# Kept PSUM banks and reordered work at the stage borders, and GpSimd's products in the delta rule behind VectorE's scaling

## The diff under test

Only the first block has the barrier ahead of it; semaphore numbers of a stage are handed out again one block later. The MLP and the tails take all PSUM banks as one tensor that stays allocated through the next projection, and TensorE computes the first projection tiles (five after the MLP, two after the first tail) in the stage before. The chain's end takes over statistics, slopes, group scaling and gains of the mixer's first two tiles, and two more tiles of the output gate's projection. The MLP's gains go from GpSimd to VectorE, the order of its first products changes, and two sums of the first product move into it. In the delta rule GpSimd waits for `x4_ready` as well, and two empty steps stand ahead of VectorE's `scaled`. In the attention stage the opening of the delta rule stands at other places, and ScalarE squares the keys before the last eviction. The diff is cut to its core.

```diff
     def block(self):
-
-        self.nc.all_engine_barrier()
+        Phase.blocks += 1
+        if Phase.blocks == 1:
+            self.nc.all_engine_barrier()
         return self.nc.Block()
...
@@ -1001,6 +1079,12 @@
                     if i + 3 < NT:
                         state(i + 3)
                     output(i)
+                dve.wait_ge(M["const_in"], START + N_MID_CONST * DMA)
+                mid_statistics(dve, s, M, 0)
+                mid_statistics(dve, s, M, 1)
+                for n in range(2):
+                    mid_slopes(dve, s, M, n)
+                    mid_gains(dve, s, M, n)
...
+                take(STORED - 1)
+                normed = [mid_groups(act, M, n) for n in range(2)]
+                for _ in range(2):
+                    for n in range(2):
+                        next(normed[n])
+                squash(0)
+                squash(1)
...
-                gp.wait_ge(const_in, START + N_CONST * DMA)
-                for n in range(NT):
-                    gp.wait_ge(centered, START + n + 1)
-                    gp.tensor_tensor(t[n % 2][:, :], t[n % 2][:, :], rows[:, 2, :], ALU.mult).then_inc(b_ready, 1)
-                    gp.wait_ge(b_ready, START + n + 1)
-                    gp.tensor_tensor(t[n % 2][:, :], t[n % 2][:, :], rows[:, 3, :], ALU.add).then_inc(x2_ready, 1)
...
+                def gains(n):
+                    j = n % 2
+                    dve.wait_ge(centered, START + n + 1)
+                    dve.tensor_tensor(t[j][:, :], t[j][:, :], rows[:, 2, :], ALU.mult).then_inc(b_ready, 1)
+                    yield
+                    dve.wait_ge(b_ready, START + n + 1)
+                    dve.tensor_tensor(t[j][:, :], t[j][:, :], rows[:, 3, :], ALU.add).then_inc(x2_ready, 1)
+                    yield
...
                 weight_sums(0)
+                b12, b21, b22 = hT[:, LO, tok(0, 1)], hT[:, HI, tok(0, 0)], hT[:, HI, tok(0, 1)]
+                dve.tensor_tensor(b12, b22, b12, ALU.subtract)
+                dve.tensor_tensor(tsums[:, 2, :, :], b21, tsums[:, 1, :, :], ALU.subtract).then_inc(first_tsums, 1)
...
+                    product(b15[:, c1], a11, b11)
+                    product(b26[:, c1], a12, b21)
                     pe.wait_ge(summed, START + 2 * n + 1)
-                    product(b26[:, c2], s2, t2)
-                    product(b15[:, c2], s1, t1)
-                    product(b15[:, c1], a11, b11).then_inc(part, 1)
-                    product(b26[:, c1], a12, b21).then_inc(part, 1)
+                    product(b15[:, c2], s1, t1).then_inc(part, 1)
+                    product(b26[:, c2], s2, t2).then_inc(part, 1)
+                    if n == 0:
+                        pe.wait_ge(first_tsums, START + 1)
                     product(b74[:, c1], a21, b12)
                     product(b74[:, c2], a22, t4).then_inc(part, 1)
                     pe.wait_ge(summed, START + 2 * n + 2)
...
+                def win_tile(u):
+                    if u == 0:
+                        pe.wait_ge(taken_a, START + 2 * WIN_AHEAD[0])
+                        pe.wait_ge(Z["win_w"][0], START + DMA)
+                    if u in (0, 2):
+                        pe.wait_ge(pair_copied, START + 7 + u // 2)
+                    else:
+                        pe.wait_ge(pair_summed, START + {1: 22, 3: 24, 4: 23}[u])
+                    for k in range(KC):
+                        mm = pe.matmul(bk[:, u if u < 3 else u + 1, 0:win_cols], hT[:, k, u * P:(u + 1) * P], win_wt[:, k, 0:win_cols], start=k == 0, stop=k == KC - 1)
+                    if u == WIN_AHEAD[0] - 1:
+                        mm.then_inc(win_made, 1)
...
-                for n in (6, 7):
-                    turn(n, 0, TURN)
-                    turn(n, 1, B5)
+                for u in range(4):
+                    win_tile(u)
+                turn(6, 0, TURN)
+                turn(6, 1, B3)
+                win_tile(4)
+                turn(7, 0, TURN)
+                turn(7, 1, B3)
+                pe.wait_ge(win_made, START + 1)
...
@@ -2336,6 +2424,7 @@
                         gp.wait_ge(tr_ready, START + m - 2)
                     gp.wait_ge(r6_ready, START + m + 1)
                     gp.wait_ge(f_ready, START + m + 1)
+                    gp.wait_ge(x4_ready, START + m + 1)
                     gp.tensor_tensor(be[:, c, :], bb[:, b, :], f[:, 2, :], ALU.mult)
                     gp.tensor_tensor(ke[:, c, :], k2[:, b, :], f[:, 2, :], ALU.mult)
                     gp.tensor_tensor(rf[:, c, :], part(m, 0), f[:, 4, :], ALU.mult)
...
@@ -2448,6 +2537,8 @@
                     yield from islice(early, 3)
                     yield from take_tr(n - 1) if behind else range(1)
                     yield from early
+                    yield
+                    yield
                     if ahead:
                         yield from scaled(n + 1)
...
-                DVE_AT = {2: 1, 3: 1, 4: 1, 5: 2, 6: 1, 7: 1}
+                DVE_AT = {2: 1, 5: 2}
...
+                    for _ in range(DVE_AT.get(m - LATE, 0)):
+                        next(opening)
                     if h == 1 and i >= 2:
                         rows_out(i - 2)
-                    for _ in range(DVE_AT.get(m - LATE, 0)):
-                        next(opening)
+                for _ in range(4):
+                    next(opening)
+                rows_out(NT - 2)
                 for _ in opening:
                     pass
-                rows_out(NT - 2)
                 rows_out(NT - 1)
...
+                            take_rows(ends_tile[u - 1])
+                        if p == NM // 2 - 2:
+                            next(opening)
                     if p < len(KEPT):
                         take_kept(p)
+                next(opening)
                 take_rows(NT - 1)
...
                     out_product(p, 1)
+                if p == NT + 1 and not last:
+                    for u in range(WIN_AHEAD[l + 1]):
+                        win_tile(u)
                 if two and not last:
                     turn(3, p - 2, xb_ready, xb)
...
                 def half(i, t, q0):
                     w, u = CHUNKS[i][2], i * NT + t
+                    if u < AHEAD:
+                        if q0 > 0:
+                            pe.sem_inc(made, 1)
+                        return
...
                             rectify(g)
                             g += 1
+                        if i == NCH - 1 and t == KEPT[0] - 1:
+                            key_squares()
                         evict(i, t)
```

## The program it belongs to

```python
def first_block(...):                       # mLSTM and gMLP mixer, then an MLP
    u, v, q, k, vv, o, gt = split_proj(modulate(x, sh1, sc1) @ w_in[l])       # the same for ctx
    hb_c, hb_l = mlstm_bidirectional(mlstm_inputs(ctx), mlstm_inputs(latent))
    y = mixer_output(u, v, hb_l, o, ...)      # layer norms, spatial gating, sigmoid(o), @ w_out
    x = deepnorm_update(x, y, g1, ln1_g, ln1_b)
    x = deepnorm_update(x, channel_mlp(modulate(x, sh2, sc2), w1, b1, w2, b2), g2, ln2_g, ln2_b)

def second_block(...):                      # two layers
    for i in range(2):
        z = rms_norm(x, norm_g[i]) @ w_in[i]                     # 1024 tokens
        y_a = rwkv7_branch(z_a, ...)          # the delta rule, 6 heads of 64, run in chunks
        y_b = dsa_branch(z_b, ...)            # indexer, top 256 keys, attention
        y_c = dilated_branch(z_c, ...)        # three dilations
        x = x + concat(y_a, y_b, y_c) @ w_out[i]
        x = x + sigmoid(rms_norm(x, ple_norm_g[i]) @ ple_w_gate[i]) * (p[i] @ ple_w_proj[i])
    return rms_norm(x, final_norm_g)

# one step of the delta rule
state = state * w_t + (state @ -kk_t) (kk_t * a_t)^T + v_t k_t^T ;  y_t = state @ r_t
```

## The kernel as it stood

| what | value |
|---|---|
| median of three runs | 3755.13 us |
| profiled execution, its own time | 3750.38 us |
| its span | 3749.1 us |
| TensorE busy | 3496.2 us (93%), 22856 matmuls |
| VectorE busy | 2162.8 us (58%) |
| ScalarE busy | 1116.3 us (30%) |
| GpSimd busy | 514.3 us (14%) |
| mean granted TensorE clock | 0.978 |
| MLP gains on GpSimd (128x1024 products) | 2.35 to 2.9 us each |

### One profiled run, no edit

The page is one execution under the profiler, slowest core; times in us unless marked ns, Lnnn a source line. Parts: engine busy times, 40 slices in busy tenths (PEclk is TensorE's granted clock), DMA queues, the critical chain, the costliest instruction groups (busy, mean ns, idle before and its releaser), DMA issues. The chain is left out here.

```text
span 3749.1 us, 57557 instructions
## 1 busy us (share of the span) xinstructions
PE 3496.2 (93%) x22856; PEld 2198.0 (59%) x22856; DVE 2162.8 (58%) x4623; ACT 1116.3 (30%) x2465; POOL 514.3 (14%) x324
## 2 busy tenths in 40 slices
PE   7999978999999997999998888998999998888998
PEld 5464444884478544655655776444655655777444
DVE  3255556446764574489977663342389977663343
ACT  2222344220122011320125555222330115555222
POOL 0020232000110010002221211210002221221210
PEclk9999989999999998999999999999999999999999
DMA  7343433234423443013333205111112332313310
GB/s 254 127 132 94 142 104 121 82 107 172 185 93 112 157 164 116 29 51 106 99 97 119 77 21 170 59 64 65 30 51 85 101 103 91 106 32 113 118 64 23
DMA packets 238730, 378.20 MB, mean 101 GB/s; under 512 B 30838, under 2 KB 168062, under 8 KB 237462
## 3 DMA queue, kind: packets, MB, share of 16 engines
q1 hardware_dynamic: 238478, 374.63, 30.3%
HBM read 291.89 MB, written 69.08 MB: 96 GB/s over the span
## 5 line engine op out<-in xcount | busy, mean ns | idle before, releaser
L3855 PE MATMUL win_acc<-across_room,across_hT 128*128 128x384 f32 (+3 forms) x2976 | 876.8, 455 | 3.8 <-PEq L83 3.8
L3855 PEld LDWEIGHTS win_acc<-across_room,across_hT 128*128 128x128 f32 x2976 | 543.4, 191 | 331.7 <-issue 14.9
L2828 DVE TENSOR_SCALAR_CACHE_REDUCE win_over<-d_sc,win_mid 128x384 uint8<-128x384 f32 (+5 forms) x384 | 337.9, 942 | 29.0 <-DVE win_mid L2839 28.6
L3693 PE MATMUL tail_wo<-tail_w_out,across_room 128*128 128x512 f32 x512 | 226.5, 596 | 6.1 <-DVE across_room L3525 6.1
L3916 ACT ACTIVATE layer_spare<-win_acc 128x384 f32<-128x384 f32 (+1 forms) x138 | 64.2, 465 | 550.0 <-PE win_acc L3855 550.0
L3704 PE MATMUL tail_wg<-tail_w_gate,across_room 128*128 128x512 f32 x512 | 224.5, 593 | 2.0 <-DVE across_room L3525 2.0
L1930 PE MATMUL mlp_bk<-across_hT,across_room 128*128 128x256 f32 x768 | 171.0, 379 | 0.0
L3693 PEld LDWEIGHTS tail_wo<-tail_w_out,across_room 128*128 128x128 f32 x512 | 96.7, 191 | 123.5 <-issue 123.5
L3704 PEld LDWEIGHTS tail_wg<-tail_w_gate,across_room 128*128 128x128 f32 x512 | 96.1, 190 | 117.1 <-issue 117.1
L1930 PEld LDWEIGHTS mlp_bk<-across_hT,across_room 128*128 128x128 f32 x768 | 146.1, 190 | 19.6
L3791 POOL TENSOR_TENSOR win_zp<-win_zp,layer_spare 128x3072 f32<-128x3072 f32 (+1 forms) x8 | 44.8, 5598 | 817.5 <-DMA win_zp<-s_z 817.5
(11 more groups left out here) (585 smaller groups left out, 6624.0 us busy)
## 6 DMA issues: line engine op xcount, KB each, us to landing
across_room<-in_w SPq DMA_DIRECT2D x96, 1024.0 KB, 6.9
across_room<-in_w_in SPq DMA_DIRECT2D x18, 1536.0 KB, 8.4
s_z<-layer_spare SPq DMA_DIRECT2D x14, 1536.0 KB, 7.2
across_room<-in_w_ada SPq DMA_DIRECT2D x8, 2048.0 KB
across_hT<-s_z SPq DMA_DIRECT2D x16, 832.0 KB, 4.7
win_zp<-layer_spare SPq DMA_DIRECT2D x8, 1344.0 KB
tail_w_out<-in_w_out SPq DMA_DIRECT2D x4, 2048.0 KB, 10.9
tail_w_gate<-in_ple_w_gate SPq DMA_DIRECT2D x4, 2048.0 KB, 19.9
```

Source lines behind the costliest of these rows:

```text
L2828: s.put(dve.tensor_scalar(over[q][:, :], sc[q][:, :], mid[:, q:q + 1], 0.0, ALU.is_gt, ALU.add, accum_out=cnt[:, q:q + 1]))
L3693: mm = pe.matmul(wo[:, c, :], yT[:, n % 2, q, :], W["out"][:, q, c * COL:(c + 1) * COL], start=q == 0, stop=q == KC - 1)
L3855: mm = pe.matmul(acc[:, u % RING, 0:w], hT[:, k, t * P:(t + 1) * P], wt[:, i % 2, k, 0:w], start=k == 0, stop=k == KC - 1)
```

## On the chip

New time over old: 0.9683, so faster.

The changed kernel takes 3635.78 us (median of three, 3630.51 to 3642.4), against 3755.13 us: a ratio of 0.9683 (95% interval 0.9657 to 0.9708), 119 us faster. The forecast was 3682 us with a range of 3650 to 3712 us, so the direction held and the size did not: the gain is 1.6 times the 73 us of the sum.

The account below looks back on a forecast made before the run. TensorE, busy for 93% of the span, sets the time, with about 250 us open. Gains of 28, 16, 6, 6, 5 and 12 us sum to 73 us off 3755.13 us: 3682 us, range 3650 to 3712 us.

Parts of the forecast that it names:

- 16 and 6 us: MLP's end: projection tiles fill TensorE's waits and VectorE takes the gains, 16 us; mixer's start: two tiles normalised early, 6 us.
- 12 us for all barriers and the MLP's first products: Stage borders and MLP start: fourteen dropped barriers and the MLP's new first products give 12 us together.
- 2.5 us for one attention border: Attention border: TensorE waits up to 7.4 us, twice; 5 us gained for both.
- The delta rule, priced at 28 us: Delta rule: GpSimd's extra wait ends its overlap with VectorE's scalings, empty steps hide some wait; 2 us for each of 14 tiles.
- the five projection tiles: MLP's end: five tiles, some 11 us of 15.18 us for 54 matmuls, move into waits of 19.5, 3.4 and 2.0 us.
- the MLP's gain and shift products: MLP's end: VectorE takes over the gains, at most 1.5 us each against some 2.4 us on GpSimd; within the 16 us.
- the way to the other side that the prediction feared: Every tile: VectorE's added gains and late GpSimd products hold up VectorE's and ScalarE's queues; 3775 us; slower by over 0.2%: 0.03.
- the 6 us of the prediction: Tail: kept banks and two early tiles cover TensorE's 7.5 us wait, 6 us.

## Afterwards

### Why the prediction was too small

**The main cause, and what the prediction said of it.** The kernel is bound by TensorE, and the change closes waits of TensorE. From the chain's last matmul to the attention's first, TensorE took 1462.5 us before and 1391.0 us after: 71.5 of the 108 us between the two traces. In the part of this stretch up to the first projection's start, the gaps of over 0.25 us fell from 71.1 to 12.4 us. The prediction had read off the largest waits (19.5 us at the MLP's end, 13.3 us at the mixer's start), took a share of each, 16 and 6 us, and left the small ones in the loops out. With 12 us for all barriers and the MLP's first products and 2.5 us for one attention border it had at most 36.5 us here. That is the failed step: the stretch was worth twice that. It consists of the mixer's first wait (12.2 us), the mixer's loop (15.4 us, not in the sum at all), the MLP's first wait (3.0 us), and the MLP and first projection up to the attention (40.9 us, its border with 5.4 us among them). The delta rule, priced at 28 us, gave 16.3 us, so an error the other way hid a part of the miss.

**The early tiles were mis-sized.** The prediction took the five projection tiles that TensorE now computes behind the MLP's last products for 11 us, from a row of 54 records in 15.18 us. A tile is 16 records, since each of its eight steps of the sum appears as two records in the trace, so a tile is 4.2 us and five are about 20 us. In the trace they lie in the wait from its first to its last microsecond. Without the early tiles (five after the MLP, two after the first tail) the kernel was 22.5 us slower, and TensorE waited 16.1 us at the MLP's end again.

**VectorE's gains were not a matter of the MLP's end.** The prediction had the MLP's gain and shift products, taken over from GpSimd, shorten the closing chain and counted them within those 16 us. With them put back on GpSimd the MLP took 13.4 us more, and of that only 1.8 us were waits at its end: 9.0 us lay in the middle, where TensorE waited for combinations that VectorE makes. In the kernel before these middle waits were 7.2 us (seven, up to 1.7 us), and they are 0.6 us after the change. Their cause is the overlap that the prediction had seen in the delta rule and had not looked for here: a combination of 128x128 that takes 0.29 us by itself took 2.3 to 2.4 us where it ran beside a product of GpSimd. Three pairs of lines, each before and after the change: TensorE's middle waits (total us, times, longest); one group of VectorE's combinations (busy us, mean ns of one | idle before); and the MLP up to the first projection (busy us of TensorE, its weight loads, VectorE, ScalarE and GpSimd, then the granted clock, the DMA share and GB/s):

```profile
PE mlp_bk L1984 <- DVE across_room L1627: 7.2, 7, 1.7
...
PE mlp_bk L2054 <- DVE across_room L1671: 0.6, 2, 0.4
...
L1626 DVE TENSOR_TENSOR mlp_aT<-mlp_aT 128x128 f32<-128x128 f32 x64 | 26.8, 419 | 2.2
...
L1670 DVE TENSOR_TENSOR mlp_aT<-mlp_aT 128x128 f32<-128x128 f32 x64 | 18.7, 292 | 2.2
...
649.50:1475.03 825.53, 787.80 (x2760) 520.95 (x2761) 484.23 (x938) 147.33 (x284) 46.42 (x18) 0.98 0.38 134
...
621.69:1430.20 808.51, 803.57 (x2841) 534.51 (x2841) 484.42 (x959) 148.69 (x292) 5.04 (x2) 1.00 0.39 139
```

VectorE took over 16 products of 1.22 us, 19.5 us of work, and its busy time in the MLP stayed at 484 us, because its operations beside GpSimd's products had been some 24 us longer than their usual length, and are some 2 us longer after the change. So the way to the other side that the prediction feared, VectorE's added gains holding up its queue, did not come: what they added was taken off elsewhere in the same queue.

**The mixer's loop was not in the sum at all.** The prediction gave the mixer 6 us, for normalising its first two tiles in the chain ahead of it. The wait ahead of the stage did fall from 13.3 to 1.1 us, while the chain ahead of it ended 2.8 us later, with more work in it. But the loop itself fell from 150.0 to 134.6 us. GpSimd's sum of the two directions now comes one tile ahead: put back at its old place it cost 7.2 us. The new order on VectorE and ScalarE is worth 4.5 us: put back, the stage was that much longer. If the two add up, the remaining 3.8 us are the first tile, which took 22.5 us before (492.3 to 514.9) and 18.8 us after (482.9 to 501.7), at another clock. Windows of before (from the chain's last matmul to the mixer's first, and the mixer; columns as above):

```profile
479.02:492.32 13.30, 0.00 (x0) 0.03 (x1) 4.68 (x18) 6.85 (x15) 3.70 (x3) 0.59 0.42 146
492.32:649.50 157.18, 137.15 (x441) 71.77 (x441) 98.19 (x289) 71.48 (x124) 46.57 (x25) 0.96 0.27 93
```

and of after:

```profile
481.83:482.92 1.09, 0.00 (x1) 0.03 (x1) 0.14 (x1) 0.60 (x1) 0.10 (x1) 1.00 0.00 0
482.92:621.69 138.77, 132.14 (x440) 68.80 (x440) 96.59 (x270) 70.13 (x119) 47.77 (x26) 1.00 0.31 105
```

Before, TensorE sat idle for 13.3 us, the granted clock fell to half (1.2 GHz) on the way, and it stayed there from 481.4 to 501.8 us, over the first tile's work. After, there is no such wait and the clock stays at 2.4 GHz. The Trainium skill, page "TensorE: Matmul & The Clock Gate", section "Part 1: The HAM clock gate", says that the array is throttled by default and that activity releases it; the two windows agree with that.

**The delta rule was right in its mechanism and too large.** The prediction said that GpSimd's products, started by the same release as VectorE's scalings, hold these up (1.17 instead of 0.56 us for three of four), and that the wait ends it: 2 us a tile. All four scalings take 0.55 us after the change. But the two stages gained 7.4 and 8.9 us, 1.2 us a tile for 14 tiles. VectorE was relieved of more: its three slow operations of 1.13 to 1.17 us are 0.6 us shorter each, 25 us over 14 tiles, and its wait for the exponentials (18.5 us in the whole trace) is gone, 44 us in all. TensorE's waits for VectorE's products of the solve, the first two rows before and the last two after (total us, times, longest), fell by 24 us:

```profile
PE rwkv_bk L2672 <- DVE rwkv_PS L2435: 20.3, 41, 1.1
...
PE rwkv_bk L2674 <- DVE rwkv_PS L2435: 7.5, 29, 0.4
...
PE rwkv_bk L2763 <- DVE rwkv_PS L2524: 2.0, 11, 0.2
...
PE rwkv_bk L2765 <- DVE rwkv_PS L2524: 1.8, 11, 0.2
```

With these nearly gone, the solve had little more to gain from a faster VectorE, whose own waits for TensorE's product of the solve grew from 85.2 to 107.4 us over the span; what sets the pace instead, no run isolates. With GpSimd's wait and the empty steps both undone the kernel was 17 us slower, and with the two empty steps alone, without GpSimd's wait, the stages took 225.6 and 228.2 us, as before. So the wait is needed for most of the gain; whether it would do without the empty steps was not tried.

**What else was right, or left out.** The tail's wait fell from 7.5 to 0.4 us, near the 6 us of the prediction, and with the early tiles undone the stretch from the tail to the second attention took 9.8 us more. The attention's border went from 7.4 to 1.9 us each time, 10.8 us for both, where the sum had 5 us. At the first of them ScalarE and VectorE worked 6.3 us past TensorE's last projection before and 1.4 us after, with the keys squared earlier. The attention stages became 4.7 and 5.5 us shorter, which the prediction did not count; in their last part TensorE's work took 13.4 us before, 6.8 us of it at the half clock of 1.2 GHz, and 8.4 us after the steps that open the delta rule were moved. No run isolates either.

The dropped barriers are small: at borders where nothing else changed TensorE's gap fell by 0.2 to 0.6 us (4.1 to 3.8 ahead of the input projection, 3.6 to 3.4 ahead of the chain, 2.4 to 1.9 and 2.5 to 1.9 ahead of the dilated stages). At the attention's first border the time from VectorE's last operation to TensorE's first matmul fell from 0.93 to 0.54 us, and all engines still begin within 0.2 us of one another. At some 0.4 us each, 14 of them are an estimated 5 to 6 us; with the MLP's first wait (7.2 to 4.1 us, now for a weight load) that is some 9 of the 12 us in the sum. The barriers were not put back alone.

**What stays open.** Of the 40.9 us between the MLP's first matmul and the attention's, the early tiles account for 17.3 and VectorE's gains for 13.4 (1264.6 us with the gains on GpSimd, against 1251.1); the attention border gives 5.4 us (7.3 to 1.9). These are parts undone one at a time and need not add up: the gains were put back into the new order of VectorE's steps, where the middle waits were 9.0 us and not the 7.2 us of before. The 1251.1 us are a little long as well: the changed kernel's trace, like the one with the gains put back, has 6.8 us at the half clock of 1.2 GHz at the projection's start, and the three runs that leave this stretch alone and have none there took 1248.4 to 1248.8 us. Against these the early tiles are worth some 20 us, and 2 to 5 us are left that no edit was traced to.

### What to carry to other kernels

When an engine is busy for 93% of the span and a change reorders the others, list all of its waits in the stretch, the small ones times their count too, and ask for each which work could end it; a sum of the largest waits alone was half of what the stretch gave. Before pricing a moved tile, count its records in the trace: here one tile was 16 of them and not eight. Where two engines have been seen to slow each other in one stage, look for operations of one shape with two lengths in every stage (here 0.29 and 2.3 us in the MLP, 0.55 and 1.17 us in the delta rule): moving the products from GpSimd to VectorE, or behind VectorE's operations, cost VectorE nothing in the first case and relieved it in the second. And an engine that waits in its order for another's result, as VectorE did for GpSimd's sums in the mixer, is helped by making that result one tile earlier, with no less work for anyone.

### What the runs showed of the hardware

VectorE's products with both operands in SBUF and GpSimd's products slowed each other in the delta rule and in the MLP. In the delta rule GpSimd's products of 128x384 took 1.02 to 1.04 us without VectorE's scalings beside them (after the change) and 1.3 us with them; the scalings took 0.55 us and 1.17 us. The same product of GpSimd in the run with the empty steps alone, where both met:

```profile
L2429 POOL TENSOR_TENSOR rwkv_rf<-across_hT,layer_spare 128x384 f32<-128x384 f32 x16 | 20.6, 1290 | 0.0
```

and in the changed kernel, where they did not:

```profile
L2430 POOL TENSOR_TENSOR rwkv_rf<-across_hT,layer_spare 128x384 f32<-128x384 f32 x16 | 16.6, 1035 | 0.0
```

In the MLP of the kernel before, a combination of 128x128 on VectorE took 2.32 instead of 0.29 us: it began 0.4 us into a GpSimd product of 2.55 us (968.48 and 968.09) and ended 0.16 us behind it. The Trainium skill, page "SBUF — State Buffer", section "SBUF: two separate sides", says that the two engines share a pair of ports and that it is an exclusive lock held for a whole instruction. The MLP's rows agree with that. In the delta rule one product and one scaling started every 1.3 us (VectorE's at 2120.13, 2121.42 and 2122.72); without the overlap GpSimd's products started 0.97 us apart and two scalings in a row 0.46 us apart, 1.43 us for a pair one behind the other, so there a small part still ran side by side. ScalarE's copies beside them kept their 0.38 us, and VectorE's maskings, with one operand in PSUM, kept 0.28 us in the middle of the collision.

A half-clock stretch can also fall into a stage that has no long wait: with the delta rule as before in the changed kernel, 10.2 us at 1.2 GHz lay inside the first delta-rule stage, whose longest wait of TensorE behind its start was 1.7 us, and it took 8.6 us longer than the second, with the same program.
